# Second layer: own queries' scores on all keys gather the normed tokens before the value weights

**Profile.** The page is one execution under the profiler, slowest core; times in us unless marked ns, Lnnn a source line. Parts: engine busy times, 40 slices in busy tenths (PEclk is TensorE's granted clock), DMA queues, the critical chain, the costliest instruction groups (busy, mean ns, idle before and its releaser), DMA issues.

```text
span 853.1 us, 9397 instructions; the slowest of 8 cores (850.3 to 853.1 us)
## 1 busy us (share of the span) xinstructions
PE 832.0 (98%) x3752; PEld 676.5 (79%) x3752; DVE 467.3 (55%) x625; ACT 373.3 (44%) x494; POOL 118.1 (14%) x129
## 2 busy tenths in 40 slices
PE   8899999999999999999999999999998999899996
PEld 7688878888787888888888888888886888778885
DVE  3773358886563332343332333344458964788985
ACT  4532357776434222231112222233246445787775
POOL 2201044433220011110000111111100010100001
PEclk9999999999999999999999999999999999999998
DMA  7424220004822222223222222210076412899991
GB/s 224 171 88 136 79 81 14 37 1 143 300 101 98 99 99 99 75 71 126 100 99 97 100 80 79 69 69 1 1 230 237 149 57 96 258 333 343 344 342 53
DMA packets 17899, 110.47 MB, mean 129 GB/s; under 512 B 2112, under 2 KB 2624, under 8 KB 5696
## 3 DMA queue, kind: packets, MB, share of 16 engines
q1 hardware_dynamic: 17856, 109.87, 37.7%
HBM read 109.34 MB, written 0.52 MB: 129 GB/s over the span
## 4 chain that ended last, share of the span: by engine, by line
PE 94%; DVE 2%; DMA 2%; ACT 1%; SPq 1%; issue 1%; POOL 0%; ACTq 0%; DVEq 0%
PE bank L335 92%; DMA xT<-in_x 2%; DVE w_lo L1158 1%; SPq L299 0%; PE bank L478 0%; POOL own_lo L1608 0%; PE bank L692 0%; DVE ht L1131 0%; DVE w_lo L1118 0%; ACT w_hi L728 0%; PE bank L590 0%; ACT w_hi L775 0%; PE bank L657 0%; DVE x_own L1557 0%; DVE sq_sum L1125 0%
## 5 line engine op out<-in xcount | busy, mean ns | idle before, releaser
L1118 DVE TENSOR_TENSOR w_lo<-raw,w_hi 128x2048 fp32r<-128x2048 f32 (+1 forms) x98 | 221.7, 2266 | 160.2 <-ACT w_hi L728 159.3
L728 ACT CAST w_hi<-raw 128x2048 fp32r<-128x2048 f32 (+1 forms) x99 | 185.2, 1872 | 110.3 <-PE bank L335 110.2
L335 PE MATMUL bank<-hB_hi,w_hi 128*128 128x512 f32 x392 | 155.3, 396 | 0.0
L335 PE MATMUL bank<-hB_lo,w_hi 128*128 128x512 f32 x392 | 154.7, 395 | 0.0
L335 PE MATMUL bank<-hB_hi,w_lo 128*128 128x512 f32 x384 | 151.5, 395 | 0.0
L919 ACT ACTIVATE silu<-silu 128x512 f32<-128x512 f32 x22 | 13.9, 633 | 171.8 <-DVE silu L1340 171.8
L335 PEld LDWEIGHTS bank<-hB_hi,w_hi 128*128 128x128 f32 x392 | 73.8, 188 | 17.5 <-issue 0.2
L335 PEld LDWEIGHTS bank<-hB_lo,w_hi 128*128 128x128 f32 x392 | 73.8, 188 | 17.3 <-issue 0.2
L335 PEld LDWEIGHTS bank<-hB_hi,w_lo 128*128 128x128 f32 x384 | 72.3, 188 | 16.9
L335 PE MATMUL bank<-hA_hi,w_hi 128*128 128x512 f32 x200 | 80.6, 403 | 5.2 <-DVE w_lo L1158 2.2
L335 PE MATMUL bank<-hA_hi,w_lo 128*128 128x512 f32 x200 | 79.5, 397 | 0.0
(11 more groups left out here) (226 smaller groups left out, 1274.9 us busy)
## 6 DMA issues: line engine op xcount, KB each, us to landing
raw<-in_w SPq DMA_DIRECT2D x95, 1024.0 KB, 6.9
xT<-in_x SPq DMA_DIRECT2D x7, 512.0 KB, 8.8
raw<-in_w SPq DMA_DIRECT2D x6, 256.0 KB, 12.7
raw<-in_w_gate SPq DMA_DIRECT2D x2, 512.0 KB, 8.0
raw<-in_w SPq DMA_DIRECT2D x2, 512.0 KB, 3.5
raw<-in_w SPq DMA_DIRECT2D x4, 128.0 KB, 5.1
xT<-in_x SPq DMA_DIRECT2D x2, 256.0 KB, 4.4
w_a<-in_a SPq DMA_DIRECT2D x1, 512.0 KB, 5.4
```

The lines of the kernel that those rows point to most:

```text
L335: return nc.tensor.matmul(out, lhsT, rhs, start=start, stop=stop)
L728: S.copy(w_hi[at][:, 0:w], raw[i][:, 0:w]).then_inc(w_hi_ready, 1)
L1118: V.tensor_tensor(w_lo[at][:, 0:w], raw[i][:, 0:w], w_hi[at][:, 0:w].bitcast(F32), ALU.subtract).then_inc(w_lo_ready, 1)
```

**Starting point.**

| what | value |
|---|---|
| time, median of 3 runs | 855.33 us (854.19 to 856.83) |
| profiled execution, its own time | 854.94 us |
| its span on the slowest core | 853.1 us (cores: 850.3 to 853.1) |
| TensorE (PE) busy | 832.0 us, 98% |
| VectorE (DVE) busy | 467.3 us, 55% |
| ScalarE (ACT) busy | 373.3 us, 44% |
| GpSimd (POOL) busy | 118.1 us, 14% |
| chain that ended last, share of PE | 94% |
| granted TensorE clock, mean of a core | 0.995 to 0.998 |

**Reference program.**

```python
proj = h @ w_in                       # h: normed tokens
q, k, v, r, a_f, a_b = split(proj)    # 512, 512, 1024, 1024, 16, 16 columns
lg_f = log_sigmoid(a_f @ w_a2[0] + b_a[0]) / 16      # lg_b alike
# forward direction, per head (dk 128, dv 256); backward is the same on flipped tokens
b = cumsum(lg)
o_t = sum_{j <= t} (q_t * exp(b_t - b_j)) . k_j * v_j
os = rmsnorm(o_f + o_b, head_g)
x = x + (os * silu(r)) @ w_out
```

**Modification.** Values of other tokens are no longer formed. Each pair of heads computes scores of the own queries on all 512 keys (the masked own scores are added to the own tile's columns through two selection matrices, `picks`), gathers with them the normed tokens into a 256-column result for each of 8 feature chunks (`gathered`), splits that into high and low parts, and multiplies it with the value weights (`heads_output`). The row factor of the norm moves into the keys (`rstd` then holds its square). To gather, the tokens are transposed (`turn_x`) between the down projection's matmuls of the first layer. The gate projection now comes before the keys; the own queries come between the two key slots; the value slots alternate with the `r` slots. The logits, their sums and exponentials are done for two heads at a time.

The core of the diff, TensorE's part:

```diff
+            def turn_x(c):
+                pe.wait_ge(x_added, 2 * KC + c + 1)
...
+                for t in range(TT):
+                    last = nc.tensor.transpose(bank[c % 2][:, t * P:(t + 1) * P], xT[:, c, t * P:(t + 1) * P], ident[:, :])
...
+                    if b and m and k == 7:
+                        turn_x(m - 1)
...
+            by_feature(S_K1[0], [4, 5], h_of[2], between={3: [do(logits, 0)]})
+            logits(1)
...
-            def state(h):
-                vs = slice(h * DV, (h + 1) * DV)
-                mm(bank[2][:, 0:DV], kt[:, 0, :], v_tok[:, 0, vs], True, True)
-                for t in range(1, TT):
-                    last = mm(bank[2][:, DV:2 * DV], kt[:, t, :], v_tok[:, t, vs], t == 1, t == TT - 1)
...
-                mm(out, a_sb[:, h % 2, 0, :], v_own[:, h * DV:(h + 1) * DV], True, False)
-                mm(out, qe[:, h, 0, :], states[:, h % 2, 0, :], False, False)
-                mm(out, qe[:, h, 1, :], states[:, h % 2, 1, :], False, True).then_inc(o_mm, 1)
...
-                by_token(S_V1 + i, half, [(4 * cb + t, ts) for t, ts in enumerate(tiles)],
-                         h_of[2], between, v1_tile)
...
+            def all_scores(h):
+                pe.wait_ge(a_summed, h + 1)
+                pe.wait_ge(kd_ready, h // 2 + 1)
...
+                for t in range(TT):
+                    out = bank[(0, 7)[h % 2]][:, t * P:(t + 1) * P]
+                    last = mm(out, kd[h][:, t, :], qe[h][:, min(t, 1), :], True, t >= 2)
+                    if t < 2:
+                        last = mm(out, picks[:, t, :], a_sb[:, h % 2, 0, :], False, True)
...
+            def gathered(pair, c):
+                m = KC * pair + c
+                if c == 0:
+                    pe.wait_ge(at_lo_ready, 2 * pair + 2)
+                if c >= 3:
+                    pe.wait_ge(g_lo_ready, m - 2)
+                out = bank[G_BANKS[pair][c % 3]][:, 0:2 * P].rearrange("p (h n) -> p h n", h=2)
+                hi, lo = at_hi_lo[pair]
+                for t in range(TT):
+                    last = three(out, (x_hi[:, c, t, :], x_lo[:, c, t, :]), (hi[:, t, :, :], lo[:, t, :, :]),
+                                 t == 0, t == TT - 1)
...
+            def heads_output(pair, half):
...
+                    for k in range(4):
...
+                        last = three(bank[O_BANKS[2 * pair + i]][:, 0:DV], (g_hi[:, kk, qs], g_lo[:, kk, qs]),
+                                     (hi[:, k, vs], lo[:, k, vs]), kk == 0, kk == KC - 1)
...
+            by_feature(S_K1[1], [4, 5], h_of[2],
+                       between={0: [turn_queries], 4: [do(own_scores, 0), do(own_scores, 1)],
+                                6: [do(all_scores, 0), do(all_scores, 1)]})
+            for c in range(KC):
+                gathered(0, c)
+                if c == 5:
+                    own_scores(2)
+                    own_scores(3)
+            all_scores(2)
+            all_scores(3)
+            heads_output(0, 0)
+            heads_output(0, 1)
+            r_gate(0)
+            for c in range(KC):
+                gathered(1, c)
+            heads_output(1, 0)
+            heads_output(1, 1)
             turn_own(0, 0, y_tok)
-            own_output(3)
+            r_gate(1)
```

The orders of ScalarE and VectorE that go with it, cut likewise (ScalarE first):

```diff
+            split(S_Q1)
+            split(S_Q1 + 1)
+            softplus(0)
+            split(S_K1[1])
+            softplus(2)
             S.mul(sq[:, 0, :], bank[6][:, :], own_col[:, 1:2]).then_inc(q_taken, 1)
+            exponentials(0)
+            exponentials(1)
+            S.copy(q_own[:, :, :], bank[0][:, :].rearrange("p (h n) -> p h n", h=NH)).then_inc(qt_taken, 1)
+            exponentials(2)
+            exponentials(3)
+            take_own_scores(0)
+            take_own_scores(1)
+            scores_high(0)
+            scores_high(1)
+            split(AT_V1[0])
+            for c in range(KC):
+                gathered_high(0, c)
+                if c in (1, 3):
+                    split((AT_V1[0] + 1, AT_R1[0])[c // 2])
+            take_own_scores(2)
+            take_own_scores(3)
...
             log_gates(0)
             log_gates(1)
+            take_k(0)
+            own_gates(0)
+            sums(0)
+            sums(1)
+            own_keys(0)
+            split(S_K1[1])
+            log_gates(2)
+            log_gates(3)
+            scaled(0)
+            scaled(1)
+            keys_scaled(0)
+            own_gates(1)
+            sums(2)
+            sums(3)
+            scores_low(0)
+            scores_low(1)
+            take_k(1)
+            own_keys(1)
+            gathered_low(0, 0)
+            scaled(2)
+            scaled(3)
...
```

More of the change, by code:

```diff
@@ L39 @@
 S_DN = (28, 45)
-S_K1, S_GATE1, S_Q1, S_V1, S_R1, S_OUT1, S_FFN1 = (51, 53), 52, 54, 56, 60, 64, 68
+S_GATE1, S_K1, S_Q1, S_V1, S_R1, S_OUT1, S_FFN1 = 51, (52, 55), 53, 56, 60, 64, 68
+AT_V1, AT_R1 = (56, 60), (58, 62)
+IN_STREAM = {AT_V1[1] + i: S_V1 + 2 + i for i in range(2)} | {AT_R1[0] + i: S_R1 + i for i in range(2)}
 UNITS_DN = KC * FB
@@ L69, in places @@
     for n in range(NSLOT):
-        start, many = next(r for r in reversed(rings) if n >= r[0])
-        i = (n - start) % many
+        start, ring = next(r for r in reversed(rings) if n >= r[0])
+        i = ring[(n - start) % len(ring)]
         uses[i] = uses.get(i, 0) + 1
@@ L149, in build @@
         with ExitStack() as r:
-            x_own, v_own, r_own = [sb(n, [P, D], F32, r) for n in ("x_own", "v_own", "r_own")]
-            k_own, q_own = sb("k_own", [P, NH, P], F32, r), sb("q_own", [P, NH, P], F32, r)
+            x_lo = sb("x_lo", [P, KC, TT, P], F32R, r)
+        with ExitStack() as r:
+            raw_6_7 = [sb(f"raw{i}", [P, SLOT], F32, r) for i in (6, 7)]
         xT = sb("xT", [P, KC, T])
@@ L171, in build @@
         with ExitStack() as r:
-            w_hi.append(sb("w_hi2", [P, SLOT], F32R, r))
-            w_lo.append(sb("w_lo2", [P, SLOT], F32R, r))
+            w_hi_3, w_lo_3 = sb("w_hi3", [P, SLOT], F32R, r), sb("w_lo3", [P, SLOT], F32R, r)
+            with ExitStack() as r2:
+                at_hi_lo = [[sb(f"at_{part}{i}", [P, TT, 2, P], F32R, r2) for part in ("hi", "lo")] for i in range(2)]
             y_tok, gained = sb("y_tok", [P, D], F32, r), sb("gained", [P, KC, P], F32, r)
@@ L195, in build @@
             a_lo = sb("a_lo", [P, FB, T], F32R, r)
+        lg, own_lg = sb("lg", [P, NH, 256 + T]), sb("own_lg", [P, 2, 2, P])
         with ExitStack() as r:
[L197 to L200, removed]
+            w_hi.append(sb("w_hi2", [P, SLOT], F32R, r))
         with ExitStack() as r:
             g_final = sb("g_final", [P, D], F32, r)
[L203 to L207, removed]
+        g_hi = sb("g_hi", [P, KC, 2 * P], F32R)
+        with ExitStack() as r:
+            raw_8_9 = [sb(f"raw{i}", [P, SLOT], F32, r) for i in (8, 9)]
+        x_hi = sb("x_hi", [P, KC, TT, P], F32R)
         piv = sb("piv", [P, NH, 2, 2])
-        piv_exp = sb("piv_exp", [P, NH, 2])
         rstd_col = sb("rstd_col", [P, 2, TT])
         own_col = sb("own_col", [P, 2])
-        raw += [sb(f"raw{i}", [P, SLOT]) for i in range(NRAW, NSIX)] + raw_deep
+        raw += [sb(f"raw{i}", [P, SLOT]) for i in range(NRAW, NSIX)] + raw_6_7 + raw_8_9
+        with ExitStack() as r:
+            w_lo.append(sb("w_lo2", [P, SLOT], F32R, r))
+        g_lo = sb("g_lo", [P, KC, 2 * P], F32R)
+        rows_g = sb("rows_g", [P, T])
+        picks = sb("picks", [P, 2, P])
+        w_hi.append(w_hi_3)
+        w_lo.append(w_lo_3)
+        a_sb = sq_sum[:, :].rearrange("p (h d n) -> p h d n", h=2, d=2)
+        cum = sq[:, 1, :].rearrange("p (h d n) -> p h d n", h=2, d=2)
+        q_own, k_own = [ht[:, i, :].rearrange("p (h n) -> p h n", h=NH) for i in range(2)]
+        kd = [lg[:, h, 0:T].rearrange("p (t n) -> p t n", t=TT) for h in range(NH)]
+        qe = [lg[:, h, T:].rearrange("p (d n) -> p d n", d=2) for h in range(NH)]
         dn_out = silu_0
@@ L310, in _ @@
                 sp.dma_start(xT[:, 2 * i:2 * i + 2, :], x_in[:, 2 * i:2 * i + 2, :]).then_inc(x_back[i], 16)
-            for n in range(S_OUT + 2, S_GATE1 + 1):
+            for n in range(S_OUT + 2, S_K1[0] + NSIX):
                 if n == S_SIX + NSIX - 1:
@@ L358, in by_feature @@
                                      k == 0, k == KC - 1)
-                    if k == at and middle is not None:
-                        middle()
+                    if k in between:
+                        for todo in between[k]:
+                            todo()
                 last.then_inc(slot_done, 1)
@@ L550, in _, with logits, do @@
             last.then_inc(slot_done, 1)
[L552 to L557, removed]
+            turn_x(KC - 1)
+            norm_sum(2, 2, 6)
+            def logits(pair):
+                if pair == 0:
+                    pe.wait_ge(a2_loaded, 16)
+                    pe.wait_ge(rows_ready, 2)
+                    pe.wait_ge(col_done, 2)
+                    pe.wait_ge(x_lo_ready, KC)
+                    pe.wait_ge(x_picked, KC)
```

(246 more changed lines are left out.)

277 lines of the change are left out of this document (114 added, 163 removed).

**Effect.**

| what | before | after |
|---|---|---|
| time, median | 855.2 us (854.2 to 856.8) | 865.9 us (864.3 to 868.4) |
| profiled execution, its own time | 854.94 us | 864.28 us |
| span of the slowest core (all cores) | 853.1 us (850.3 to 853.1) | 862.3 us (856.1 to 862.3) |
| mean granted TensorE clock of a core | 0.995 to 0.998 | 0.981 to 0.990 |

The account below looks back on a forecast made before the run. TensorE was taken to bound the kernel where the change acts; 14 us less work, less 12 to 15 us of waits, plus 3 us back, gave about 4 to 5 us faster: 850.5 us, range 841 to 860.

Parts of the forecast that it names:

- the three waits that it names: TensorE waits: second key slot's split 4 to 5 us, scores over all keys 6 to 7, second pair about 4 more.
- Saved TensorE work, 14 us: Value, transpose and state work removed, 288 gather matmuls of 256 columns and small ones added: TensorE some 14 us less.
- The stated way to end slower: 256-column matmuls cost 0.14 us in place of 0.115, mask waits grow by 2 us: about 860 us; slower had chance 0.18.
- Waits, 12 to 15 us in the mixer: Most of TensorE's saving is lost again to waits, 12 to 15 us, with fewer matmuls to hide the gates.
- The late split of the second key slot: VectorE sums the first two heads' logits first, so its split comes 4 to 5 us after TensorE wants it.
- the first pair's masked scores: ScalarE takes own scores behind the exponentials of heads 2 and 3; scores over all keys stand 6 to 7 us.
- the second pair's: The second pair of heads waits about 4 us more behind the gathered copies.
- The output projection's stall, 3 us back: The output projection's stall becomes some 3 us shorter, as its second half is ready earlier.
- Weight loads don't bind: Weight loads shouldn't bind, since deeper buffers start as early relative to the projection; no size given.

Follow-up runs that it names:

- control: Kernel before with the artificial wait's tile and two DMAs, but TensorE asks for them only before the fourth value slot, when long landed: 859.3 us.

**Why the prediction was wrong.**

The forecast was 850.5 us, in a range of 841 to 860 us; 865.9 us was measured. **The main cause: TensorE's waits in the new order were priced at their own length, while the long ones, of 2.8 to 4.0 us, also dropped TensorE's clock to half for some microseconds of full work behind them.** On the slowest core all four did, on every other core at least three. Filling these four waits with 53 useless matmuls, with nothing else changed, brought the kernel from 865.9 to 855.4 and 856.4 us. The waits themselves cost about as much as the change saves in matmuls.

The forecast also added its own terms up wrongly: the three waits that it names, 4 to 5, 6 to 7 and 4 us, make 14 to 16 us, not 12 to 15. By these the sum is 1 to 3 us faster, not 4 to 5. That moves the forecast by about 3 us of the 15 by which it missed.

- *Saved TensorE work, 14 us: right.* Values of all tokens and states go, 288 matmuls of 256 columns come. With the spare matmuls in, the kernel stood 1.4 us over the one before, with 14.1 us more of waits, spare matmuls counted as waiting; so about 13 us of work were saved. TensorE's busy time says 15: 829.5 us, less 12.3 for the 53 spare matmuls, against 832.0. The gather matmul costs 0.12 us where 0.11 to 0.12 was read from the value product of the first layer. The stated way to end slower, 0.14 us a matmul and 2 us more of mask waits, did not happen; and with its 860 us it stood only at the edge of the range.
- *Waits, 12 to 15 us in the mixer: nearly right in sum, by luck in part.* The waits foreseen were sized too high, and others made up for it. The late split of the second key slot was put at 4 to 5 us and took 2.8; the first pair's masked scores at 6 to 7 and took 3.1; the second pair's at 4 and took 4.0: 9.9 us together. Not foreseen were 3.9 us for the last low part of the normed tokens, 1.8 us for the gate `r`, 1.6 us for the second gather's low parts and 0.7 us for the residual, 8.0 us together. The 3.9 us has a story of its own. The gate projection now comes first and asks for the last chunk after 3 us, where the key product that stood first before asked after 10. And VectorE splits a key slot at that moment, beside which GpSimd's subtraction took 3.19 us; with the split put behind it, it took 1.26 us, and the wait fell from 3.9 to 2.0 us. The Trainium skill's "GPSIMD Engine Reference", section "8. Key points", says that GpSimd shares its SBUF interfaces with VectorE and contends with its instructions of two SBUF inputs; these two numbers agree.
- *The output projection's stall, 3 us back: failed.* The wait for its own low parts is 0.9 us in place of 1.4, and the wait for those of the last feed-forward is 1.4 us in both kernels; but ScalarE's second `r` half, which the new order puts there, adds 1.8 us just ahead. From the turning of the second half of the own tokens to the last feed-forward it is 12.7 us in place of 13.3: 0.6 us came back.
- *The clock: the step that failed.* The forecast has no term for it. The kernel before shows 1.00 all through the mixer, so its rows held no price; but they also held few waits there, 2.2 us, and a forecast that adds 15 us of them leaves the ground on which a constant clock was read. The runs beside the 53 spare matmuls say the same: with ScalarE's copies of the own scores moved forward the kernel had 6.7 us less of waits and took 11.7 to 12.4 us less (853.5 us); 26 spare matmuls in two of the waits that were left took it to 848.5 us. And an artificial wait of 4.5 us in the kernel before, measured against a control in the traces, cost 6.3 to 7.4 us. The Trainium skill's "TensorE: Matmul & The Clock Gate", section "HAM oscillation — how this bites in real kernels", describes the same of a kernel whose TensorE waits for DMAs: behind such a wait the engine's clock is throttled and the next work starts cold. Its section "Terms" puts the loss at the throttled time times one minus the share of the clock that is left, here half of it. The trace nearly agrees: at 0.50 a matmul of 512 columns starts every 0.43 us, at full clock every 0.23 us. Not shown is why the clock fell behind a wait on some cores and not on others: that of 2.8 us left it full on two of eight, that for the first pair's masked scores on four.
- *Weight loads don't bind: right.* The last feed-forward takes 96.0 us at a clock of 0.98, where it took 94.7, and no wait of TensorE there is for weights.

The sum as measured: 13 us of matmul time saved (what is left over when the rest is known), 14 us of waits more, 9 to 10 us of lowered clock: about 10.7 us slower. With the own scores copied early and the first two waits filled with spare matmuls, the kernel took 848.5 us, 6.0 us under the kernel before. That this lies close to the forecast of 850.5 us is no credit to it: two edits that it didn't have were needed.

**What to carry to other kernels.**

When a change replaces hiding work by a chain of short steps, count the waits that TensorE will have and give the long ones a price above their own length: here 6.3 to 7.4 us for one of 4.5. The price isn't fixed: single waits of 1.6 and 1.8 us left the clock full, and the clock also fell once behind three shorter ones. In a kernel that keeps TensorE busy, work that covers a wait is worth more than its time, and even useless matmuls of the wait's length may gain: here 53 of them gained 9 to 10 us. In an in-order engine's queue look for the step that TensorE needs standing behind steps that it doesn't need yet: two copies behind twelve exponentials, and two behind the last gathered copies, were worth 11.7 to 12.4 us.

**What the runs showed of the hardware that was not expected.**

- Equal waits gave unequal losses. All cores of the changed kernel had the same waits within 0.8 us in sum, but their mean clock was 0.981 to 0.990 and their spans 856.1 to 862.3 us. The time is that of the slowest core, so it takes the worst of eight draws. In the kernel with the artificial wait, cores 2 and 4 both waited 4.5 us and lost 6.3 and 7.4 us.
- GpSimd's operations stretch beside VectorE's split: the subtraction took 3.19 us instead of 1.29, and two masks of the second pair 2.59 us instead of 0.54. VectorE's split itself kept its length, 2.29 and 2.33 us, but VectorE's next addition, begun while the subtraction still ran, took 1.75 us where the one before the split took 0.68.
- A tile of 16 bytes a partition, placed ahead of the others, and two small DMAs made the kernel before 5 us slower without any wait added (859.3 us). The loss begins long before the DMAs: at clock 1.00, core 2 started 1120 instructions from 300 to 560 us, and 1111 with the tile. All eight cores show it, 1116 to 1121 before and 1111 or 1112 with the tile. Moved addresses are a guess; it wasn't tried.

```profile
300.00:560.00 260.00, 260.00 (x1120) 210.80 (x1119) 86.42 (x77) 65.04 (x61) 23.93 (x19) 1.00 0.26 93
```

```profile
300.00:560.00 260.00, 260.00 (x1111) 209.01 (x1110) 86.23 (x76) 62.01 (x57) 22.10 (x17) 1.00 0.29 93
```
